# Slot tables by TensorE and rows gathered by token number, with fourteen experts cast ahead

## The edit

Rows are no longer scattered. The normalised rows go to U2D in token order while C runs, and TensorE builds a table from slot to token: for each of 32 half-tiles of pairs, a one-hot of the position in its class times a one-hot of the class (expert or further block) weighted with tile number and row number, summed in PSUM. VectorE turns the sums into token numbers. In M, GpSimd gathers each expert's rows from U2D by two indirect transfers (slots 0 to 127 and 128 to 191, the latter twice for the two halves of the output row); empty slots are skipped. The filling of XB goes. Fourteen experts are cast ahead, not ten; six more casts run in B and six after the output projection. The residual tiles have four buffers, not two.

```diff
-    PRE = (0, 1, 2, 3, 7, 12, 16, 20, 24, 28)
+    PRE = (0, 1, 2, 3, 6, 9, 12, 15, 18, 21, 24, 26, 28, 30)
-    CAST_B = (5, 15, 25, 35)
+    CAST_B = (3, 7, 11, 15, 19, 23, 27, 31, 35, 39)
+        NH, NU = 4, 3
         def sp_B(e):
-            e.wait_ge(c_zx, 2)
-            empty_rows(e, 0, 6)
...
-                    empty_rows(e, 6, 12)
...
-            empty_rows(e, 12, NZ)
-            e.wait_ge(c_zero, 16 * NZ)
         def sp_C(e):
...
+                if io > 2:
+                    jo = io - 3
+                    e.wait_ge(pl_u2, jo + 1)
+                    e.dma_start(out=U2D[jo * 128:(jo + 1) * 128, 0:512], in_=u2b[jo % NU].bitcast(I32)).then_inc(st_u2[jo % NU], 16)
...
+            e.dma_start(out=U2D.rearrange("(t p) c -> p t c", p=128)[:, :, 512:516], in_=tail.bitcast(I32)).then_inc(st_tail, 16)
         def pe_C(e):
...
+            for s in range(2 * NTO):
+                e.wait_ge(d_op, s + 4)
+                e.matmul(pf[2][:, 0:2 * NCL].rearrange("p (v q) -> p v q", v=2), lhsT=ohp[:, s, 0:128], rhs=rhs_t[:, s, :, :], start=(s == 0), stop=(s == 2 * NTO - 1))
+                ins = e.matmul(pf[3][:, 0:2 * NEXP].rearrange("p (v q) -> p v q", v=2), lhsT=ohp[:, s, 128:256], rhs=rhs_t[:, s, :, 0:NEXP], start=(s == 0), stop=(s == 2 * NTO - 1))
+            ins.then_inc(p_rk, 1)
         def dve_C(e):
...
+                e.tensor_tensor(out=r_eq, in0=down(trib[:, 512:512 + NCL], 2 * NTO), in1=across(r_q, NCL), op=ALU.is_equal).then_inc(d_op, 1)
+                e.wait_ge(d_op, 1)
+                e.tensor_scalar(out=rhs_t[:, :, 1, :], in0=r_eq, scalar1=rvec[:, 90:91], scalar2=None, op0=ALU.mult).then_inc(d_op, 1)
+                e.tensor_tensor(out=rhs_t[:, :, 0, :], in0=r_eq, in1=across(trib[:, 574:606], NCL), op=ALU.mult).then_inc(d_op, 1)
+                for s in range(2 * NTO):
+                    e.tensor_scalar(out=ohp[:, s, :], in0=trib[:, 256:512], scalar1=r_p[:, s:s + 1], scalar2=None, op0=ALU.is_equal).then_inc(d_op, 1)
...
         def pool_C(e):
...
+            e.wait_ge(p_cg, 2 * NTO)
+            e.wait_ge(d_h2, 2 * NTO)
+            for m in range(NCB, NCAST):
+                cast(e, m, c_pre)
...
-            for io in range(NTO):
-                e.indirect_dma_start(out=XB[:, :], out_offset=bass.IndirectOffsetOnAxis(ap=idx1[:, io:io + 1], axis=0),
-                                     in_=u2ti[:, io, :], in_offset=None, bounds_check=bound, oob_is_err=False).then_inc(st_xb, 16)
-                e.indirect_dma_start(out=XB[:, :], out_offset=bass.IndirectOffsetOnAxis(ap=idx2[:, io:io + 1], axis=0),
-                                     in_=u2ti[:, io, :], in_offset=None, bounds_check=bound, oob_is_err=False).then_inc(st_xb, 16)
-            e.wait_ge(st_xb, 32 * NTO)
         def pool_M(e, ...):
+            def gather_rows(ex):
+                b, c2 = ex % 2, NCL + ex
+                e.indirect_dma_start(out=xsi[b][:, 0, :], out_offset=None, in_=U2D[:, :],
+                                     in_offset=bass.IndirectOffsetOnAxis(ap=toki[:, ex:ex + 1], axis=0),
+                                     bounds_check=bt, oob_is_err=False).then_inc(ld_xs[b], 16)
+                e.indirect_dma_start(out=xsi[b][:, 1, :], out_offset=None, in_=U2D[:, :],
+                                     in_offset=bass.IndirectOffsetOnAxis(ap=toki[:, c2:c2 + 1], axis=0),
+                                     bounds_check=bt, oob_is_err=False).then_inc(ld_xs[b], 16)
...
             for ex in range(NEXP):
                 e.wait_ge(p_dn, DN0[ex + 1])
+                e.wait_ge(d_wt, 4 * (ex + 1))
+                if ex + 2 < NEXP:
+                    e.wait_ge(p_tx, TX["t2", ex][0] + 1)
+                    gather_rows(ex + 2)
                 if has_ov(ex + 2):
                     gather_w(ex + 2)
                     e.wait_ge(p_tx, TX["to", ex][0] + 1)
-                    gather_rows(ex + 2)
+                    e.wait_ge(d_wo, 3 * (ex + 1))
+                    gather_ov(ex + 2)
                 if ex + NBUF < NEXP:
                     load_expert(e, ex + NBUF)
         def sp_M(e):
-            for ex in range(NEXP):
-                b, r0 = ex % 2, ex * CAP
...
-                e.dma_start(out=xsi[b][:, 0, :], in_=XB[r0:r0 + 128, :]).then_inc(ld_xs[b], 16)
-                e.dma_start(out=xsi[b][0:64, 1, :], in_=XB[r0 + 128:r0 + CAP, :]).then_inc(ld_xs[b], 16)
-                e.dma_start(out=xsi[b][64:128, 1, 512:516], in_=XB[r0 + 128:r0 + CAP, 512:516]).then_inc(ld_xs[b], 16)
```

More of the change, by code:

```diff
@@ L29 @@
 NOV = 30
-OV0 = NEXP * CAP
-NROW = OV0 + NOV * 128
+VOV = 4096
+NCL = NEXP + NOV
 XW = 1032
@@ L240, in build_program @@
         attO = sb("attO", [128, 4, OWN], BF16)
+        NH, NU = 4, 3
+        OVW = W0 - 3 * 6144
+        XS0 = OVW - 3 * XW
         AR.off = ME2
[L243 to L246, removed]
         LG = sb("LG", [128, NTO, 36])
+        tail = sb("tail", [128, NTO, 4])
+        ss2 = sb("ss2", [128, 2])
@@ L248, in build_program @@
+        rs2 = sb("rs2", [128, 2])
         MR = AR.off
-        xo = [sb("xo%d" % i, [128, D]) for i in range(2)]
-        h2t = [sb("h2t%d" % i, [128, D]) for i in range(2)]
+        xo = [sb("xo0", [128, D])]
+        h2t = [sb("h2t%d" % i, [128, D]) for i in range(NH)]
+        assert AR.off <= XS0
+        AR.off = OVW
         u2 = [sb("u2%d" % i, [128, D]) for i in range(2)]
         u2Tf = [sb("u2Tf%d" % i, [128, 8, 128]) for i in range(2)]
+        u2b = [sb("u2b%d" % i, [128, D], BF16) for i in range(NU)]
@@ L253, in build_program @@
         junk2 = sb("junk2", [128, D], BF16)
-        ss2 = sb("ss2", [128, 2])
-        rs2 = sb("rs2", [128, 2])
-        AR.off = max(AR.off, M0 + 16384)
+        assert AR.off <= OVW + 6144
+        AR.off = OVW + 6144
+        xo.append(sb("xo1", [128, D]))
+        assert AR.off <= M0 + 16384
+        AR.off = M0 + 16384
         wout = sb("wout", [128, 8, D], BF16)
-        MCE = AR.off
-        assert MCE <= W0 - 4096
+        assert AR.off <= W0 - 6144
         AR.off = MR
         r_gmax, r_m4, r_t1, r_m8, r_t2, r_gs, r_gw, r_e2, r_w1, r_w2 = [sb("r", [128, NTO]) for _ in range(10)]
-        r_s1, r_s2, r_e1 = [sb("r", [128, NTO]) for _ in range(3)]
@@ L265, in build_program @@
         r_dg, r_sc4, r_oh4, r_ex4 = [sb("r", [128, NTO, 4]) for _ in range(4)]
         r_es, r_d1, r_sc8, r_oh1, r_oh2, r_es2 = [sb("r", [128, NTO, 8]) for _ in range(6)]
-        r_pe = sb("r_pe", [128, NTO, 4, 8])
         r_oa, r_ob, r_oh = [sb("r", [128, NTO, NEXP], BF16) for _ in range(3)]
-        r_mb, r_sl = [sb("r", [128, NTO, NEXP]) for _ in range(2)]
+        r_mb, r_mb2, r_sl = [sb("r", [128, NTO, NEXP]) for _ in range(3)]
         r_x, r_nb, r_bv = [sb("r", [128, NEXP]) for _ in range(3)]
-        r_cmp = sb("r_cmp", [128, NEXP, 16])
+        r_big = sb("r_big", [128, 1024])
@@ L272, in build_program @@
+        r_pe = r_big[:, 0:512].rearrange("p (t g x) -> p t g x", t=NTO, g=4)
+        r_cmp = r_big[:, 512:1024].rearrange("p (x k) -> p x k", x=NEXP)
+        r_eq = r_big.bitcast(BF16)[:, 0:2 * NTO * NCL].rearrange("p (s q) -> p s q", s=2 * NTO)
         r_cum = [sb("r_cum", [128, 16 + NEXP]) for _ in range(2)]
-        r_ge = sb("r_ge", [128, NOV, NEXP])
[L274 to L278, removed]
+        r_v, r_e, r_cnt, r_ov, r_p, r_q = [sb("r", [128, 2 * NTO]) for _ in range(6)]
@@ L279, in build_program @@
+        r_tab = sb("r_tab", [128, 2 * (NCL + NEXP)])
+        r_ta, r_tb = [sb("r", [128, NCL + NEXP]) for _ in range(2)]
+        assert AR.off <= XS0
+        AR.off = MC
+        r_ge = sb("r_ge", [128, NOV, NEXP])
+        r_ge2 = sb("r_ge2", [128, 2 * NTO, NOV])
+        assert AR.off <= ME2
+        AR.off = W0 - 6144
+        ohp = sb("ohp", [128, 2 * NTO, 256], BF16)
+        rhs_t = sb("rhs_t", [128, 2 * NTO, 2, NCL], BF16)
+        assert AR.off <= W0
         wgb, wub, wdb = [], [], []
@@ L292, in build_program @@
             wdo.append(sb("wdo%d" % i, [128, 4, D], BF16))
-        AR.off = ME
+        AR.off = XS0
         xsf = [sb("xsf%d" % i, [128, 2, XW // 2]) for i in range(2)]
@@ L299, in build_program @@
         xvi = [v.bitcast(I32) for v in xvf]
+        assert AR.off <= OVW
+        AR.off = ME
         xT = [sb("xT%d" % i, [128, 8, CAP], BF16) for i in range(2)]
@@ L312, in build_program @@
         wto = [sb("wto%d" % i, [128, 2]) for i in range(2)]
-        assert AR.off <= OVW
+        assert AR.off <= XS0
         NF = 5
@@ L1301, in build_program @@
         c_wo = sem("c_wo")
-        ld_xo, st_h2 = sem2("ld_xo"), sem2("st_h2")
+        ld_xo = sem2("ld_xo")
+        st_h2, st_u2 = [sem("st_h2%d" % i) for i in range(NH)], [sem("st_u2%d" % i) for i in range(NU)]
         p_cg, d_h2, a_rs, d_u2, pl_u2, p_tu, a_u2T, p_rt, d_lg, d_rt, a_rt = (
@@ L1305, in build_program @@
             sem("a_u2T"), sem("p_rt"), sem("d_lg"), sem("d_rt"), sem("a_rt"))
-        p_rk, d_idx, d_wrow, st_xb = sem("p_rk"), sem("d_idx"), sem("d_wrow"), sem("st_xb")
```

(125 more changed lines are left out.)

117 lines of the change are left out of this document (45 added, 72 removed).

## The program it belongs to

```python
h = h + concat(gla, dilated_attention) @ w_out
u = rmsnorm(h, norm2_w)
g_sel = argmax(u @ wg + bg)                       # one of 4 groups
top_v, top_i = top_k(e_logits[rows, g_sel], 2)    # two of its 8 experts
weights = softmax(g_logits)[rows, g_sel][:, None] * softmax(top_v)
expert = g_sel[:, None] * 8 + top_i
# every (token, expert) pair, sorted by expert:
y = (silu(x @ w_gate[e]) * (x @ w_up[e])) @ w_down[e]     # 1024 -> 512 -> 1024
h = h + sum over the two experts of weight * y
out = rmsnorm(h, final_norm_w)
```

## The kernel as it stood

| | us |
|---|---|
| median of 3 runs | 1651.95 |
| lowest and highest | 1651.39, 1694.58 |
| span of the profiled execution (slowest core) | 1652.7 |
| spans of the eight cores | 1614.7 to 1652.7 |

### One profiled run, no edit

How to read it: one execution, slowest core, us unless ns; L and a number is a source line. 1 busy time by engine, 2 the same in 40 slices (tenths; PEclk the granted TensorE clock), 3 DMA queues, 4 the chain that set the end, 5 groups by cost and what they waited for, 6 DMA issues and landing times.

```text
span 1652.7 us, 32313 instructions; the slowest of 8 cores (1614.7 to 1652.7 us)
## 1 busy us (share of the span) xinstructions
PE 1168.2 (71%) x10108; PEld 740.8 (45%) x10108; DVE 820.7 (50%) x1770; ACT 642.3 (39%) x1539; POOL 629.3 (38%) x713
## 2 busy tenths in 40 slices
PE   2889999998547666739940687868788878787500
PEld 1445555555224444516630454545555545555300
DVE  1446767665435368964463243433343433333367
ACT  2646676666457996653410111111111111111133
POOL 1225555543334343313337353534443444443100
PEclk8999999999655798969965798989998999999855
DMA  9678988974679669368724299999999999999898
GB/s 190 149 142 162 165 163 147 156 156 100 122 191 210 183 175 247 120 163 267 239 95 192 53 168 227 172 183 214 183 213 185 223 186 213 183 215 194 284 280 330
DMA packets 115138, 307.37 MB, mean 186 GB/s; under 512 B 35764, under 2 KB 69812, under 8 KB 96604
## 3 DMA queue, kind: packets, MB, share of 16 engines
q0 software_dynamic: 47424, 166.28, 53.3%
q1 hardware_dynamic: 67548, 139.02, 27.7%
HBM read 533.48 MB, written 133.39 MB: 404 GB/s over the span
## 4 chain that ended last, share of the span: by engine, by line
PE 40%; DMA 28%; issue 11%; ACT 7%; DVE 6%; POOL 5%; POOLq 1%; SPq 1%; ACTq 0%; DVEq 0%
DMA arena<-XB,arena 16%; PE p_pf L458 9%; PE p_pf L1801 5%; PE p_pf L1750 4%; DMA out<-arena 3%; PE p_pf L478 3%; ACT arena L1219 2%; PE p_pf L1762 2%; DMA arena<-KS 2%; DMA arena<-w_in 2%; PE p_pb L1195 2%; DMA H<-arena 1%; PE p_pf L499 1%; DMA KS<-arena 1%; PE p_pb L1347 1%
## 5 line engine op out<-in xcount | busy, mean ns | idle before, releaser
L458 PE MATMUL p_pf<-arena 128*128 128x512 bf16 x1024 | 239.7, 383 | 6.2 <-DMA arena<-w_in 6.2
L1750 PE MATMUL p_pf<-arena 128*128 128x192 bf16 x2048 | 183.9, 251 | 7.0 <-issue 4.8
L1750 PEld LDWEIGHTS p_pf<-arena 128*128 128x128 bf16 x2048 | 176.0, 100 | 22.7 <-issue 17.6
L1838 ACT ACTIVATE arena<-p_pf 128x192 f32<-128x192 f32 x128 | 39.0, 329 | 362.3 <-PE p_pf L1750 342.5
L458 PEld LDWEIGHTS p_pf<-arena 128*128 128x128 bf16 x1024 | 97.2, 99 | 114.5 <-issue 10.6
L1219 ACT ACTIVATE arena<-p_pf,arena 128x512 bf16<-128x512 f32 x192 | 128.5, 824 | 28.2 <-PE p_pf L1168 27.4
L1653 POOL DMA_INDIRECT arena<-ewg,arena x30 | 31.0, 1034 | 281.4 <-PE p_pf L1801 271.4
L1762 PE MATMUL p_pf<-arena 128*128 128x512 bf16 x480 | 112.5, 378 | 16.7 <-DVE arena L1918 8.5
L1918 DVE TENSOR_TENSOR arena<-arena,p_pf 128x192 bf16<-128x192 f32 x128 | 42.7, 353 | 135.7 <-ACT arena L1838 101.7
L1195 PE MATMUL p_pb<-arena 128*64 128x128 bf16 (+1 forms) x1280 | 68.2, 247 | 48.8 <-POOL arena L1241 19.3
L1241 POOL TENSOR_TENSOR arena<-arena 128x512 bf16<-128x512 bf16 x48 | 57.0, 1188 | 102.5 <-ACT arena L1219 102.5
(11 more groups left out here) (264 smaller groups left out, 2630.3 us busy)
## 6 DMA issues: line engine op xcount, KB each, us to landing
arena<-xw SPq DMA_DIRECT2D x48, 512.0 KB, 6.0
arena<-ewg POOLq DMA_DIRECT2D x22, 1024.0 KB
arena<-ewu POOLq DMA_DIRECT2D x22, 1024.0 KB
arena<-ewd POOLq DMA_DIRECT2D x22, 1024.0 KB, 28.2
XB<-arena SPq DMA_DIRECT2D x19, 1032.0 KB, 17.4
arena<-YT SPq DMA_DIRECT2D x16, 1024.0 KB, 11.7
WGS<-ewg POOLq DMA_DIRECT2D x10, 1024.0 KB, 12.7
WUS<-ewu POOLq DMA_DIRECT2D x10, 1024.0 KB, 13.0
```

Source lines behind the costliest of these rows:

```text
L458: ins = e.matmul(t[:, 0:c1 - c0], lhsT=xnT[i % 2][:, c, :], rhs=wtile[c0][:, c, :], start=(c == 0), stop=(c == 7))
L1750: ins = e.matmul(pf[u % 3][:, t * 256:t * 256 + CAP], lhsT=w[:, c, fc * 128:(fc + 1) * 128], rhs=xT[ex % 2][:, c, :], start=(c == 0), stop ...
L1838: e.activation(out=sgb[q % 2][:, 0:CAP], in_=pf[u % 3][:, 0:CAP], func=AF.Silu).then_inc(a_sl, 1)
```

## Timing with the edit

Change in run time: +1.6%.

| | us |
|---|---|
| median of 4 runs, changed kernel | 1679.62 |
| lowest and highest | 1669.87, 1702.07 |
| median of 4 runs, kernel before | 1651.67 |
| ratio, with its 95% interval | 1.0158 (1.0106 to 1.0211) |
| span of the profiled execution (slowest core) | 1681.4 |

The kernel became slower by 1.6%.

A forecast was written before the change was run, and what follows sets the result against it. Bounds taken: the row scatter between routing and experts, and the DMA engines in the expert stage. Scatter 28 us, copies 33, residual waits 14 and casts 0 made 75 us off: 1577 us, range 1535 to 1622.

The forecast's parts named there:

- the ring: Expert stage: rows landing 16 us after the last down projection, 13 us work behind; float32 expert 29 us, total about 1685 us.
- the DMA share of 0.98: Expert stage of the kernel before: DMA engines taken as the limit, at a share of 0.98.
- Four more experts from copies: Expert stage: 10 us of DMA saved each, 40 us, counted as 33 us because TensorE's limit is close too.
- The extra casts: Twelve extra casts find DMA room left by the writes of empty rows: 0 us.
- The scatter gone: Between routing and experts: scatter, landing and gate (54 us) replaced by table, PSUM copy and gather (about 26 us): 28 us off.
- Two waits on the residual store: Waits of 11.8 and 12.9 us get two more buffers; new store and casts take part back: 14 us off.

## Review

### Why the prediction was wrong

The forecast was 1577 us, with 1535 to 1622 us as its range, and a time more than 2% shorter at 84%. Measured were 1679.6 us, 1.58% slower than before. The forecast also named, as the strongest way to the other side, the wait that then came; it gave a time more than 2% longer 6%, and one within 2%, where the measured one lies, 10%.

**The main cause: the fetch of rows came one expert later.** Before, SyncE loaded the rows of the expert after next as soon as their buffer was free, at the start of an expert. In the changed kernel GpSimd gathers them, and only after the last down projection of an expert, so the rows of the next expert but one are asked for when the next one begins, and TensorE wants them halfway through that one. Four cores (4 to 7, on the die where semaphores came in time, see the last section) waited 120 to 143 us for rows. In the kernel before the four such cores (0 to 3) had waited 95 to 109 us, and for the further block's rows, which are needed later. The expert stage grew from 622.5 to 666.1 us, means over the cores. With the gathers issued one expert earlier and nothing else changed the kernel took 0.9866 (0.9838 to 0.9893) of the time before, against 1.0149 (1.0084 to 1.0215) as it was: 2.8% or 46 us. With the transposes moved behind the down projection instead, it took 0.9991 (0.9932 to 1.0050). With the gathers early and ten copies as before, the stage took 618.5 us on four such cores of another chip, against 620.8 us on those of the kernel before: nothing of the loss is left.

**Where the forecast failed on it.** It saw the ring (landing 16 us after the last down projection, 13 us of work behind it, 29 us for an expert read as float32), gave it 1685 us (its own terms, 1577 and 103, add up to 1680), and dismissed it, since "the shorter queue mostly prevents that". Turns of 28 to 29 us are in the trace (19 to 20 us to the landing and 9 of work), but not for every float32 expert: on core 6 three experts with one copy among them took 28.4, 21.0 and 15.5 us, and so on in much the same way. When the gather stood behind the load of a copy, TensorE had no wait; behind the first float32 load it waited 7 to 11 us, behind the second 3 to 5. So the queue was short enough for about one expert in three, not for most. And it counted the DMA share of 0.98 as the bound that would stay: it fell to 0.88. That 1685 us is close to the measured 1679.6 is luck: it made the expert stage 70 us longer (103 less the 33 of the copies) and the rest 42 us shorter; measured were 44 us longer and 15 us shorter.

**Four more experts from copies, 33 us off: it gave 8, and with the gathers early 22.** The 33 us assumed that the DMA engines bound the stage. With late rows they don't, and ten against fourteen copies changed the stage from 666.3 to 657.9 us. With early rows the DMA share from 1200 to 1300 us was 0.99 with ten copies and 0.94 with fourteen, and the stage took 618.5 against 596.0 us on four cores each, of two chips. Why it was 22 and not 33 stays open. The 10 us a copy were worked out from 82.6 us for four experts and 23.3 us for one read as float32. In that stretch the four took 19.8, 17.2, 22.4 and 23.3 us, and the one from the copy was the third: 23.3 us is not what each expert read as float32 takes.

**The extra casts, no cost: they cost 15 us.** Ten experts cast ahead against fourteen, with the rest alike, gave 7.8 us in the stages before the output projection and 6.9 us in the routing gap. In total, ten and fourteen copies were 1.0121 (1.0022 to 1.0221) and 1.0149 (1.0084 to 1.0215) with late rows, 0.9891 (0.9846 to 0.9937) and 0.9866 (0.9838 to 0.9893) with early ones: no difference that these runs can tell. That the room left by the writes of empty rows would carry twelve casts was wrong, if not by much: with the writes gone and the casts in, the part up to the output projection grew by 2.0 us in all.

**The scatter gone, 28 us off: 17.3 us.** With ten copies, that is without late casts, the gap from the last matmul of the output projection to the experts' first transpose was 64.3 us and not 90.9, near what the forecast said. With the late casts it was 70 to 74 us. The chain of waits of the changed kernel on core 5, in the gap (start us, us, what):

```profile
862.65 6.29 DVE arena L1480
...
873.05 28.83 DMA U2D<-arena
...
903.46 1.10 POOL arena L1709
```

The store of the tails (four numbers a token, 16 bytes each to 2,048 places) stands behind the six late casts, and every engine waits for it at the gate. It landed 29 to 35 us after its issue; with no cast there, 4 us. But the length of a piece of the chain is not its cost. The table was made meanwhile and finished at 900.7 us on this core, so the store, landed at 901.9 us, held the gate 1.1 us, and on the other seven cores 3.0 to 7.0 us. The table itself came later too, 62.2 us after the projection's last matmul and 59.2 us with ten copies (seven of eight cores). GpSimd issues the late casts ahead of its memsets, which ended 30.4 us after that matmul and not 27.4, and a small VectorE operation on the way to the table, L1480, ends with them. It took 5.7 to 7.0 us here and 1.6 us in the kernel before.

**Two waits on the residual store, 14 us off: 1.6 us more.** The forecast took the stores' pieces of the chain, 11.8 and 12.9 us, for waits. On the same core VectorE stood idle for the store 7.0 us in all (us in total, times, longest):

```profile
DVE arena L1540 <- DMA H<-arena: 7.0, 3, 3.9
```

That wait is gone, and the next one took its place. VectorE waited 16.4 and 19.6 us (cores 0 and 6) for the load of the residual's input, three times on the slowest core's chain with 10.4, 8.6 and 15.6 us, at a DMA share of 1.00 from 740 to 800 us (0.77 to 0.89 before, on cores 0 and 6). With ten copies the projection took 99.1 us against 99.3, so it isn't the casts; the new store of normalised rows, 256 KB a tile, was not taken out alone.

So of the sum's terms one was about right, though only without the late casts, the others were too large, and the wait that the forecast dismissed decided the sign.

### What to carry to other kernels

When a transfer moves from one engine to another, compare what each waits for before it issues, not only how long it takes: here the same gathers, issued one expert later, cost 46 us, because their issue came behind a wait for the last matmul of the expert before. A wait in a ring counts fully, so write the ring down (issue, landing, work to the next issue) and believe it over a busy share of 0.98, which is the state of the old kernel. A piece of the chain is not a cost either: ask when the next thing on the same gate would have been ready. And work put into idle DMA time should not be issued ahead of a small store, or of other work on the same engine, that a gate waits for: here that was 7 us.

### What the runs showed of the hardware

**Semaphores of TensorE come late on one die while GpSimd issues transfers.** Four cores of one die show it: cores 4 to 7 in the kernel before, 0 to 3 in the changed one. By the trace's updates of the semaphore that the up projection counts, the eighth came 5.5 us after the start (median) on the other four, and 7.1 to 7.5 us (before) or 9.8 to 10.3 us (after) on these. The late updates come in a bunch at about 7 and 10 us, which is when GpSimd has issued its run of seven transfers before, and of nine after. That the issues cause it was not tried. TensorE then waits longer for VectorE to free a PSUM bank; core 1 of the changed kernel:

```profile
PE p_pf L1807 <- DVE arena L1957: 59.6, 31, 3.6
PE p_pb L1768 <- DMA arena<-U2D,arena: 27.8, 8, 6.0
PE p_pf L1807 <- issue: 21.3, 28, 3.6
```

In the changed kernel this takes the place of most of the wait for rows (the stage took 669.8 us there, 662.5 on the others). With the gathers early it shows: 615.7 us there against 596.0, and those cores set the time. Why it takes one die was not tried.

**A small VectorE operation stood through GpSimd's memsets.** VectorE's operations and, below, GpSimd's on core 6 of the changed kernel (start us, us, what):

```profile
849.16 0.25 DVE L1478 RECIPROCAL arena<-arena 128x16 f32<-128x16 f32 x1
849.33 6.42 DVE L1480 TENSOR_SCALAR arena<-arena 128x16 f32<-128x16 f32 x1
855.85 0.25 DVE L1482 RECIPROCAL arena<-arena 128x16 f32<-128x16 f32 x1
```

```profile
848.68 3.58 POOL L1631 MEMSET arena<- 128x4096 bf16 x1
852.14 3.58 POOL L1632 MEMSET arena<- 128x4096 bf16 x1
```

It ends with the second memset, at 855.7 us, and its neighbours of the same size take 0.25 us. The Trainium skill, "SBUF — State Buffer", section "SBUF: two separate sides", says that VectorE in a two-port mode and GpSimd share a pair of ports as an exclusive lock, and that the loser stands still for the whole instruction. The trace agrees for this one, in that it stood still beside a memset, and it stood through a second one too, 6.4 us in all. Whether it ran in such a mode the trace does not tell; other VectorE operations beside the memsets kept their time.
